# Attention: a block's sums and values leave their bank at once, and both heads of a pair are inverted and scaled together

## The edit

ScalarE writes the logarithm of a block's sums to one half of `rc`, and VectorE at the same time copies the unscaled values to the same half of a new buffer `Vt` (the room of the second `rc`); each marks the bank, which is free after both (`drains=2`). When both heads of a pair are there, one exponential of 128 partitions inverts them (`inv`), and one multiply of 128 partitions scales them (`scale`). The first logarithm and the first copy of a pair wait until the pair before it is scaled (`v_on`), since there is one `rc` and one `Vt`.

```diff
-    for u in range(len(units) + 5):
+    for u in range(len(units) + 6):
...
+        if u - 4 in ends and ends.index(u - 4) % 2 == 1:
+
+            out.append(("inv", ends.index(u - 4) // 2))
+        if u - 5 in ends and ends.index(u - 5) % 2 == 1:
+            out.append(("scale", ends.index(u - 5) // 2))
         if u - 3 in ends:
-            out.append(("rcp", ends.index(u - 3)))
+            n = ends.index(u - 3)
+            out += [("ln", n), ("vcp", n)]
         if 2 <= u < len(units) + 2:
             out.append(("PV", u - 2))
-        if u - 4 in ends:
-            out.append(("scale", ends.index(u - 4)))
...
-    rc = [at(o_rc + 2048 * i, F32, 512) for i in range(2)]
+    rc = at(o_rc, F32, 512)
+    Vt = at(o_rc + 2048, F32, 512)
...
-            B.take(("O", n), 6 + n % 2, fills=0)
+            B.take(("O", n), 6 + n % 2, drains=2, fills=0)
...
-            elif st[0] == "rcp":
+            elif st[0] == "ln":
...
-                if n_o >= 2:
-                    evacuated(("O", n_o - 2))
-                e.wait_ge(p_pv, u + 1)
-                engine.activation(out=rc[k][slo:slo + 64, :], in_=bank(b)[slo:slo + 64, :], func=AF.Ln).then_inc(a_rln, 1)
-                e.wait_ge(a_rln, n_o + 1)
-                engine.activation(out=rc[k][slo:slo + 64, :], in_=rc[k][slo:slo + 64, :], func=AF.Exp, scale=-1.0).then_inc(a_rc, 1)
+                e.wait_ge(v_on, n_o // 2)
+                e.wait_ge(p_pv, ENDS[n_o] + 1)
+                engine.activation(out=rc[vlo:vlo + 64, :], in_=bank(b)[slo:slo + 64, :], func=AF.Ln).then_inc(B.drained[b], 1)
+            elif st[0] == "inv":
+                j = st[1]
+                for n_o in (2 * j, 2 * j + 1):
+                    evacuated(("O", n_o))
+                engine.activation(out=rc, in_=rc, func=AF.Exp, scale=-1.0).then_inc(a_rc, 1)
...
             if st[0] == "scale":
+                j = st[1]
+                p, c, hh, k2 = UN[ENDS[2 * j]]
+                e.wait_ge(a_rc, j + 1)
+                TT(out=oT[:, p, c * 512:(c + 1) * 512], in0=Vt, in1=rc, op=ALU.mult).then_inc(v_on, 1)
+            elif st[0] == "vcp":
                 n_o = st[1]
...
-                e.wait_ge(a_rc, n_o + 1)
-                TT(out=oT[vlo:vlo + 64, p, c * 512:(c + 1) * 512], in0=bank(b)[vlo:vlo + 64, :], in1=rc[n_o % 2][slo:slo + 64, :], op=ALU.mult).then_inc(B.drained[b], 1)
...
+                e.wait_ge(v_on, n_o // 2)
+                e.wait_ge(p_pv, ENDS[n_o] + 1)
+                CP(out=Vt[vlo:vlo + 64, :], in_=bank(b)[vlo:vlo + 64, :]).then_inc(B.drained[b], 1)
```

More of the change, by code:

```diff
@@ L530, in build_program @@
     d_q = [None] + [sem(f"d_q{p}") for p in range(1, 4)]
-    p_pv, a_rln, a_rc = sem("p_pv"), sem("a_rln"), sem("a_rc")
+    p_pv, a_rc, v_on = sem("p_pv"), sem("a_rc"), sem("v_on")
     d_wga, d_gla = sem("d_wga"), sem("d_gla")
@@ L1102, in act_program @@
                 engine.activation(out=PT[u % NPT][:, :, n0:512], in_=bank2(b)[:, :, n0:512], func=AF.Exp, scale=SCALE).then_inc(B.drained[b], 1)
-            elif st[0] == "rcp":
+            elif st[0] == "ln":
                 n_o = st[1]
-                u = ENDS[n_o]
                 b = B.of["O", n_o][0]
-                slo = 64 if UN[u][2] == 0 else 0
-                k = n_o % 2
+                vlo, slo = (0, 64) if n_o % 2 == 0 else (64, 0)
                 if n_o == 0:
@@ L1384, in dve_program @@
             if st[0] == "scale":
+                j = st[1]
[3 more added lines that the diff above has]
+            elif st[0] == "vcp":
                 n_o = st[1]
-                p, c, hh, k2 = UN[ENDS[n_o]]
-                vlo, slo = (0, 64) if hh == 0 else (64, 0)
                 b = B.of["O", n_o][0]
-                e.wait_ge(a_rc, n_o + 1)
-                TT(out=oT[vlo:vlo + 64, p, c * 512:(c + 1) * 512], in0=bank(b)[vlo:vlo + 64, :], in1=rc[n_o % 2][slo:slo + 64, :], op=ALU.mult).then_inc(B.drained[b], 1)
+                vlo = 64 * (n_o % 2)
+                if n_o == 0:
+                    for c in range(NC4):
+                        e.wait_ge(d_k0[c], 32)
+                    e.wait_ge(d_k1, 32)
+                e.wait_ge(v_on, n_o // 2)
+                e.wait_ge(p_pv, ENDS[n_o] + 1)
+                CP(out=Vt[vlo:vlo + 64, :], in_=bank(b)[vlo:vlo + 64, :]).then_inc(B.drained[b], 1)
             elif st[0] == "F" and st[2] == PIECES[st[1][0]] - 1:
```

## The program it belongs to

```python
def mla_attention(q, k, v):            # called with 8 heads, q and k 96 wide, v 64 wide
    ...
    def block(args):
        i, qi = args
        s = jnp.einsum('bqhd,bkhd->bhqk', qi, k, preferred_element_type=jnp.float32) * scale
        qpos = i * Q_BLOCK + jnp.arange(Q_BLOCK)
        s = jnp.where(kpos[None, :] <= qpos[:, None], s, -jnp.inf)
        p = jax.nn.softmax(s, axis=-1)
        return jnp.einsum('bhqk,bkhd->bqhd', p.astype(v.dtype), v)
```

## Baseline

| | |
|---|---|
| time, median of 3 (lowest to highest) | 760.86 us (760.44 to 761.4) |
| profiled execution: its own time; span of the slowest core | 763.82 us; 762.3 us |
| TensorE busy (PE) | 714.1 us, 94% |
| ScalarE busy (ACT) | 438.0 us, 57% |
| VectorE busy (DVE) | 387.4 us, 51% |
| share of the chain that ended last | PE 74%, ACT 7%, issue 7%, DVE 5%, DMA 5% |

### One profiled run, no edit

How to read it: one execution, slowest core, us unless ns; L and a number is a source line. 1 busy time by engine, 2 the same in 40 slices (tenths; PEclk the granted TensorE clock), 3 DMA queues, 4 the chain that set the end, 5 groups by cost and what they waited for, 6 DMA issues and landing times.

```text
span 762.3 us, 12033 instructions; the slowest of 8 cores (753.6 to 762.3 us)
## 1 busy us (share of the span) xinstructions
PE 714.1 (94%) x3704; PEld 342.3 (45%) x3704; DVE 387.4 (51%) x628; ACT 438.0 (57%) x781; POOL 61.9 (8%) x153
## 2 busy tenths in 40 slices
PE   3979998999999999999998999899999999999996
PEld 2534444444444444433334555344444444444442
DVE  6856654655355131366655988523222333233676
ACT  5777578788888798666665777522222111111544
POOL 5312010000000000000002333210000000000000
PEclk9999999999999999999999999999999999999999
DMA  8946081000000000600053554789210200000696
GB/s 206 251 131 118 9 130 21 1 15 1 1 15 1 1 1 1 110 2 0 1 101 52 73 85 88 116 162 198 54 39 6 50 2 1 0 1 1 218 308 247
DMA packets 37759, 53.71 MB, mean 70 GB/s; under 512 B 27569, under 2 KB 28081, under 8 KB 35650
## 3 DMA queue, kind: packets, MB, share of 16 engines
q1 hardware_dynamic: 34386, 33.48, 17.0%
q0 software_dynamic: 3312, 19.47, 14.9%
HBM read 56.28 MB, written 8.39 MB: 85 GB/s over the span
## 4 chain that ended last, share of the span: by engine, by line
PE 74%; ACT 7%; issue 7%; DVE 5%; DMA 5%; POOL 1%; DVEq 0%; ACTq 0%; SPq 0%; POOLq 0%
PE psum L994 15%; PE psum L920 7%; PE psum L1004 7%; PE psum L989 7%; PE psum L890 6%; PE psum L936 6%; PE psum L908 6%; PE psum L823 5%; PE psum L983 4%; PE psum L786 3%; DMA arena<-x 2%; PE psum L927 2%; ACT arena L1102 2%; DMA arena<-arena 2%; PE psum L801 1%
## 5 line engine op out<-in xcount | busy, mean ns | idle before, releaser
L1102 ACT ACTIVATE arena<-psum 128x1024 bf16<-128x1024 f32 (+1 forms) x160 | 145.8, 934 | 30.4 <-PE psum L890 15.4
L1196 ACT ACTIVATE arena<-psum 128x512 f32<-128x512 f32 x64 | 38.2, 597 | 155.3 <-PE psum L994 155.3
L994 PE MATMUL psum<-arena 128*128 128x512 bf16 x512 | 121.0, 379 | 0.0
L936 PE MATMUL psum<-arena 128*128 128x512 bf16 x384 | 90.3, 384 | 1.3 <-ACT arena L1158 1.3
L890 PE MATMUL psum<-arena 96*128 96x512 bf16 (+1 forms) x320 | 89.1, 347 | 2.2 <-ACT arena L1102 2.0
L908 PE MATMUL psum<-arena 128*128 128x512 bf16 (+1 forms) x320 | 84.7, 346 | 5.1 <-DVE arena L1390 5.0
L994 PEld LDWEIGHTS psum<-arena 128*128 128x128 bf16 x512 | 50.0, 98 | 60.7 <-issue 0.5
L823 PE MATMUL psum<-arena 128*128 128x512 bf16 x256 | 74.1, 378 | 0.8 <-ACT arena L1030 0.4
L989 PE MATMUL psum<-arena 128*128 128x512 bf16 x256 | 60.5, 379 | 0.0
L920 PE MATMUL psum<-arena 128*128 128x512 bf16 x256 | 58.2, 380 | 0.4 <-DVE arena L1321 0.4
L1495 DVE SCALAR_TENSOR_TENSOR arena<-arena,psum 128x512 bf16<-128x512 f32 x32 | 22.0, 688 | 70.8 <-ACT arena L1196 70.8
(11 more groups left out here) (150 smaller groups left out, 1001.0 us busy)
## 6 DMA issues: line engine op xcount, KB each, us to landing
arena<-x SPq DMA_DIRECT2D x32, 512.0 KB, 8.5
arena<-w_blocks POOLq DMA_DIRECT2D x16, 1024.0 KB, 10.8
out<-arena SPq DMA_DIRECT2D x15, 512.0 KB, 4.0
arena<-w_cq POOLq DMA_DIRECT2D x3, 256.0 KB, 14.2
arena<-arena SPq DMA_DIRECT2D x12, 64.0 KB, 2.3
arena<-w_uq POOLq DMA_DIRECT2D x1, 576.0 KB, 10.7
arena<-w_ckv POOLq DMA_DIRECT2D x1, 512.0 KB, 22.2
arena<-w_ukv POOLq DMA_DIRECT2D x1, 512.0 KB, 15.3
```

What stands on the lines that cost most here:

```text
L936: mm = engine.matmul(bank(b), lhsT=w[:, kc, (m % 4) * 128:(m % 4 + 1) * 128], rhs=hT[:, kc, c * 512:(c + 1) * 512], start=(kc == 0), stop= ...
L994: mm = engine.matmul(bank(b), lhsT=wg[:, kc, cols], rhs=hT[:, kc, sl], start=(kc == 0), stop=(kc == 7))
L1102: engine.activation(out=PT[u % NPT][:, :, n0:512], in_=bank2(b)[:, :, n0:512], func=AF.Exp, scale=SCALE).then_inc(B.drained[b], 1)
L1196: engine.activation(out=yt[n % 2], in_=bank(b), func=AF.Tanh, scale=0.5).then_inc(B.drained[b], 1)
```

## A guess before measuring

The prediction took TensorE to set the pace where the change acts, so only its waits counted. From 760.9 us it took 5.0 us of bank waits and added back 1.0 us: 757.0 us, between 755.0 and 760.3 us.

## Measured

New time over old: 0.990, so faster.

The kernel takes 753.5 us (median of 4 executions, 751.7 to 754.23) where it took 760.73 us: ratio 0.990, 95% interval 0.9881 to 0.992.

A forecast was written before the change was run, and what follows sets the result against it.

The forecast's parts named there:

- 5.0 us in six places: Attention: TensorE's waits for a block's output bank, none over 1.5 us, all covered by freeing it earlier: minus 5.0 us.
- ScalarE was said mostly to follow TensorE: Attention: ScalarE mostly follows TensorE, so its 16 fewer exponentials of 0.63 us were nearly free.
- VectorE to stand idle 54.5 us for the inverses alone: Attention: VectorE idles 54.5 us waiting for inverses, so 16 added multiplies of about 0.69 us, 11 us, were nearly free.
- The 10 us of exponentials that ScalarE lost: Attention: ScalarE loses 16 of 32 exponentials of 0.63 us, 10 us of its work, held nearly free.
- 1 us was even taken back: Attention: TensorE, no longer held, catches up with the exponentials here and there: plus about 1 us.
- The prediction's strongest case for a slower kernel: Shared buffers: logarithms wait for the previous pair's multiply at 15 pairs, 10 us lost against 5 gained, about 766 us; unlikely.

## Review

### Why the prediction was too small

**The main cause of the measured outcome is ScalarE's lost work; the early release comes second.** Leaving 15 of the 32 inverting exponentials out of the kernel before, and releasing the banks as before (first heads' 0.6 us sooner, which won 0.7 us), took it from 761.93 to 756.29 us, ratio 0.9933. Releasing the banks early and leaving ScalarE's work alone took it from 761.46 to 759.89 us, ratio 0.9983. The change does both: 0.990. In attention, where all of it lies, that is 5.0 us, 1.1 us and 8.0 us; the missing 2 us come only when both are there. Added to the other, the lighter ScalarE was worth 6.9 us and the early release 3.0 us, so ScalarE's share is the larger one either way. (The run with the release alone gave VectorE 10 us of work that the change doesn't give it; with all that the filling matmuls lost there counted back, the release alone would come to an estimated 3.4 us, still less than 5.0.) The trace of the change by itself points the other way: there 5.7 us were won ahead of values matmuls and 2.8 us ahead of scores. But where a wait stood doesn't tell what its removal is worth, since without the lighter ScalarE another wait took its place. The other way round, with the 32 exponentials put back into the changed kernel nothing was left of the gain (762.1 us), though that run also lost overlap on ScalarE.

**Right: which wait the early release removes.** The prediction counted 5.0 us in six places where a values matmul waited for its output bank. With the change these waits are all but gone: 7.6 us of idling ahead of the values' weight loads became 1.0 us.

**Wrong, and the step that failed: ScalarE was said mostly to follow TensorE, and VectorE to stand idle 54.5 us for the inverses alone, "so both are nearly free".** For VectorE that held: its load rose by 11.6 us, and though the filling matmuls' named waits for it rose from 1.6 to 2.3 us, their start-to-start time in all did not (0.1 us less). For ScalarE it did not. The 10 us of exponentials that ScalarE lost were given no value, and 1 us was even taken back for the exponentials' pace; in the change 2.8 us were won ahead of score matmuls instead. ScalarE's mean load in the first 40 us was 33.2 us, which leaves room on average; at some block ends there was none. Logarithm and inverse (0.59 and 0.63 us) stood between two units' exponentials of about 1 us, so that the second one was late, its bank of scores came free late and a score matmul two units on waited, some 0.5 us at a time. With 15 of the first heads' inverses left out, the idle time ahead of the scores' weight loads fell from 8.8 to 4.0 us over the whole of attention. About half of the 9.4 us of ScalarE work left out reached TensorE as time: 5.0 us.

The profile of before showed it. Ahead of the score matmuls' weight loads stood 8.5 us in 19 places, marked "issue" between 98 and 318 us; the row ahead of the matmuls themselves, which named ScalarE, had only 2.0 us. The larger number named no releaser, and the prediction did not use it. Both rows show the same waits: one weight load stood 0.53 us while its matmul stood 0.39 us, because the matmul ahead still ran for part of that time.

**Wrong too: the 5.0 us were taken for the early release's own.** They are paid out only where ScalarE has room. Around the shortest blocks, two units long, both limits stand one behind the other: with the early release alone, TensorE started its values matmul sooner and then, in two of the four pairs of heads, waited 0.8 and 0.6 us for ScalarE to free a bank of scores; elsewhere filling matmuls waited for VectorE. On top of the lighter ScalarE the release was worth 3.0 us of attention, from 213.9 to 210.9 us.

**What held half of the cores back: a DMA.** TensorE now comes to the scores of query group 2 of the first pair so early that on half of the cores the queries' rows are not there yet. On core 0 of the kernel after, timeline view:

```profile
110.81 0.13 PEld L895 LDWEIGHTS psum<-arena 96*128 96x128 bf16 x2 [1.87 <-issue]
110.85 0.59 PE L895 MATMUL psum<-arena 96*128 96x512 bf16 x2 [1.72 <-DMA arena<-arena]
```

Cores 0, 1, 3 and 6 stood 1.4 to 1.7 us there (before, 0.9 us was the most on any core whose rows show this wait) and took 211.4 to 211.8 us for attention; the other four stood 0.2 us or not at all and took 209.9 to 210.3 us. In the profiled execution the slowest core, core 0, is one of the four. In the other executions the slowest were cores 7, 0 and 4, and no trace tells whether they waited, so what this wait costs the kernel's time is not shown.

**The way to the other side did not happen.** The prediction's strongest case for a slower kernel was the shared pair of buffers, at which each pair would wait for the multiply of the pair before. VectorE's copies waited 0.3 us for it in all, twice. Of ScalarE's 32 logarithms one stood 0.3 us with no releaser named, 0.4 us after such a multiply had ended; the only other wait of a logarithm, 0.8 us, was for TensorE and was there before too.

**The merged inverse costs what one cost.** An exponential of 128 partitions and 512 columns took 622 ns, one of 64 partitions 628 ns. So merging two heads halves ScalarE's bill for the inverses. The Trainium skill, page "ScalarE: Activation LUTs", section "What ACT_TABLE_LOAD costs", gives 186 ns plus 0.833 ns for each element of a partition for an instruction with immediate scale and bias, for 512 elements an estimate of 613 ns by that page; the trace agrees within 3%, on 64 partitions as on 128.

### What to carry to other kernels

Ask of each piece of work that leaves an engine which later transfer or bank it delayed, even when that engine's mean load leaves room: short pieces that stand between two regular ones delay the second, and the wait appears on another engine a step or two later. Read the idle time ahead of weight loads as well as ahead of matmuls, with or without a named releaser. When two limits stand one behind the other, removing one pays little, so price them together, and merge half-filled instructions where their cost goes by columns and not by partitions.

### What the runs showed of the hardware beyond that

ScalarE's instructions overlap only in some cases. In the kernel before, 15 of the 32 logarithms began 0.10 to 0.12 us before the instruction ahead of them had ended, and 14 of 30 exponentials were overlapped in the same way by what followed; they were those of second heads, partitions 0 to 63, and those of first heads, partitions 64 to 127, overlapped with neither neighbour. ScalarE's timeline in the kernel before shows such a second head, whose inverse ends at 120.14 us, after the next instruction's start:

```profile
119.51 0.63 ACT L1119 ACTIVATE arena<-arena 64x512 f32<-64x512 f32 x1
120.05 1.99 ACT L1102 ACTIVATE arena<-psum 128x1024 bf16<-128x1024 f32 x2
```

In the kernel after, whose logarithms read one half of the partitions and write the other, none of the 32 overlapped the instruction ahead, while the 128-partition inverses did. The section of the Trainium skill's page "ScalarE: Activation LUTs" named above has back-to-back instructions overlap by about 93 ns; the trace agrees for second heads and for 128 partitions and not for the others. Partitions alone are not the rule: with the exponentials put back into the changed kernel, those on partitions 0 to 63 did not overlap with what followed them either (of either head, none of the 31 exponentials that another instruction followed at once did). What decides it stays open.
